# Feed-forward gate and up blocks: three token tiles that fill in turn, or together

## The chip, the cores and the metric

The kernel runs on one core of one Trainium2 chip. The time is the device time of one launch in microseconds (us). Five engines work side by side, each through its own list of instructions, and wait for each other by semaphores: TensorE (PE; its weight loads are listed apart as PEld), VectorE (DVE), ScalarE (ACT), GpSimd (POOL) and SyncE (SP, which issues transfers).

## The reference

It is one step of a two-layer decoder over 1024 prompt tokens and 8 sample tokens, 1032 columns in all, with a model width of 1024. The first layer mixes by a gated recurrence, the second by differential attention; each layer ends in the same feed-forward network, and that is the part the change touches:

```python
def swiglu_ffn(x, w_gate_up, w_down):          # D_FF = 2816
    g, u = jnp.split(x @ w_gate_up, 2, axis=-1)
    return (jax.nn.silu(g) * u) @ w_down
...
x = x + swiglu_ffn(rmsnorm(x, norm_ffn[l]), w_gate_up[l], w_down[l])
```

## The kernel before

Activations lie with features on the 128 partitions: `X` (the residual, `resid` in the profile) is 8 blocks of 128 features by 1032 tokens. The tokens are cut into three tiles of 344 (`NT`, `TS`). Every product of the feed-forward network is made of three matmuls, so that float32 accuracy comes out of a faster operand type: weights and activations are each split into a high and a low part, and high by high, high by low and low by high are summed (`split_product`, L707; its three matmuls are L709, L710 and L711). `XH` and `XL` are `act_hi` and `act_lo` in the profile, `WH` and `WL` are `w_hi` and `w_lo`.

The 2816 hidden features are 22 chunks of 128. For a chunk, TensorE computes a gate block (m = 0) and an up block (m = 1), each over 8 contraction steps k and for three token tiles t: 72 matmuls for a block, 144 for a chunk. The results lie in six PSUM banks, 0 to 2 for the gate and 3 to 5 for up. Two chunks make a pair; its output products (`down`, L791, operands `h_hi` and `h_lo`) are 24 groups of 6 matmuls, 144 again, which go through banks 6 and 7 in turn.

The order on TensorE, in both layers' networks: chunk 0 (`first_slab`, L733, which has k outermost already, and each bank for three matmuls at a time), chunk 1, then ten times {an even chunk, an odd chunk, `down` of the pair before}, and a last `down`. So 21 chunks in each network, 42 in all, go through the lines that the change rewrites (L781 to L789), and 20 times an odd chunk is followed by a `down`. In these lines a token tile's 24 matmuls are issued in one go (`group`, L713, with k innermost), then those of the next tile. Ahead of each tile stands the wait for its bank: for a gate tile that the chunk before has been through the activation (`ffn_silu`), for an up tile that the hidden values of the chunk before are out of their bank (`ffn_h_ready`). Behind the first gate tile stands `retire` (L755): it tells POOL that the weight buffer before this one is free.

VectorE does, in this order: three scalings of the gate tiles (L2021), then for each up tile a scaling (L2024) and the product with the activated gate (L2027); for an odd chunk the 24 additions of the pair's output to the residual follow (L2044, one for each group of `down`), with the low parts of the hidden values (L2033) behind additions 5, 9 and 13. In `down`, group q waits on TensorE for addition q - 2, since there are two banks (`ffn_down_free`, L800):

```python
for t in range(NT):                                            # chunk(c), VectorE
    dve.wait_ge(ffn_gu_full, c * 6 + (F * 6 + t + 4))
    v.tensor_tensor(PS[:, 3 + t, 0:TS], PS[:, 3 + t, 0:TS], RS[:, tile(t)], ALU.mult)
    ...
    v.tensor_tensor(PS[:, 3 + t, 0:TS], SIL[:, tile(t)], PS[:, 3 + t, 0:TS], ALU.mult)
...
chunk(c + 1)
add_pair(j * 2 + u, rest=(c + 1, 1 - u, 1, used))
```

ScalarE applies the activation to the gate tiles (L1554) and casts the products to `h_hi` (L1559). POOL splits each weight slab into its two parts (L668, L672), four instructions each, into two buffers in turn; SP loads the next slab when the stage is free.

Of the kernel before, what the change touches and what calls it, by code (L numbers as in the profile page):

```python
# [35 lines left out]
C = D // P  # L36
# [4 lines left out]
NT = 3  # L41
TS = T // NT
# [38 lines left out]
def build(nc, i, o):  # L81
    ctx = ExitStack()
    with ctx:
# [7 lines left out]
        def place(name, shape, dt=F32):  # L91
            size = int(np.prod(shape[1:])) * (2 if dt == BF16 else 4)
            t = at(name, shape, dt, cursor[0])
            cursor[0] += (size + 31) // 32 * 32
            return t
# [4 lines left out]
        XH = place("act_hi", [P, C, T], F32R)  # L100
        xl_at = cursor[0]
        XL = place("act_lo", [P, C, T], F32R)
# [4 lines left out]
        WH = [place(f"w_hi{s}", [P, SLAB], F32R) for s in range(2)]  # L107
        WL = [place(f"w_lo{s}", [P, SLAB], F32R) for s in range(2)]
# [25 lines left out]
        PS = ctx.enter_context(nc.psum_tensor("ps", [P, 8, 512], F32))  # L134
# [8 lines left out]
        def sem(name):  # L143
            return ctx.enter_context(nc.semaphore(name))
# [23 lines left out]
        ffn_silu = sem("ffn_silu")  # L168
        ffn_prod = sem("ffn_prod")
        ffn_gu_full = sem("ffn_gu_full")  # L170
        ffn_h_ready = sem("ffn_h_ready")
# [134 lines left out]
        def tile(t):  # L306
            return slice(t * TS, (t + 1) * TS)
# [15 lines left out]
        def part(name, shape, dt=F32):  # L323
            t = at(name, shape, dt, w[0])
            w[0] += int(np.prod(shape[1:])) * (2 if dt == BF16 else 4)
            assert w[0] <= arena + 65536
            return t
# [7 lines left out]
        F = part("hg_f", [P, T])  # L335
# [367 lines left out]
        def _(pe):  # L703
# [3 lines left out]
            def split_product(out, wh, wl, xh, xl, first, last):  # L707

                pe.matmul(out, wh, xh, start=first, stop=False)  # L709
                pe.matmul(out, wh, xl, start=False, stop=False)  # L710
                return pe.matmul(out, wl, xh, start=False, stop=last)  # L711

            def group(slot, m, t, bank):  # L713

                wh = WH[slot][:].rearrange("p (k m n) -> p k m n", k=C, m=2)
                wl = WL[slot][:].rearrange("p (k m n) -> p k m n", k=C, m=2)
                for k in range(C):
                    last = split_product(PS[:, bank, 0:TS], wh[:, k, m, :], wl[:, k, m, :],
                                         XH[:, k, tile(t)], XL[:, k, tile(t)], k == 0, k == C - 1)
                return last  # L720
# [12 lines left out]
            def first_slab(ph, slot, signal, before, outs=2, sums_at=None, banks_after=None):  # L733


                wh = WH[slot][:].rearrange("p (k m n) -> p k m n", k=C, m=2)
                wl = WL[slot][:].rearrange("p (k m n) -> p k m n", k=C, m=2)
                for k in range(C):
                    pe.wait_ge(operand_split, hi_before(ph) + k + 1)
                    for m in range(outs):  # L740
                        for t in range(NT):
                            if k == 0 and banks_after:
                                pe.wait_ge(banks_after[0], banks_after[1] + 3 * m + t)
                            last = split_product(PS[:, 3 * m + t, 0:TS], wh[:, k, m, :], wl[:, k, m, :],
                                                 XH[:, k, tile(t)], XL[:, k, tile(t)], k == 0, k == C - 1)
                            if k == C - 1:
                                last.then_inc(signal, 1)
                    if k == 0 and before:
                        retire(*before)
                    if k == sums_at:  # L750
                        norm_sum(ph)
                    elif sums_at and k == sums_at + 1:
                        norm_sum_sample(ph)

            def retire(signal, done):  # L755


                pe.wait_ge(signal, done)
                pe.sem_inc(w_used, 1)  # L759
# [8 lines left out]
            def ffn(ph, n0):  # L768
                F = 0 if ph == "f0" else 2 * NPAIR
                def gate_up(c, slot, n, downs, first=False):  # L770

                    pe.wait_ge(w_split, n + 1 + OPENED)
                    if first and ph == "f0":
                        first_slab("ffn0", slot, ffn_gu_full, (proj_full, 24 + OPENED), sums_at=3, banks_after=(proj_free, 25))
                        return
                    if first:
                        pe.wait_ge(wob_free, 24)
                        pe.wait_ge(d_act, D_ACT["ss"])
                        first_slab("ffn1", slot, ffn_gu_full, None, sums_at=2)
                        return  # L780
                    for m in range(2):  # L781
                        for t in range(NT):

                            pe.wait_ge((ffn_silu, ffn_h_ready)[m], c * 3 + (F * 3 + t - 2))
                            last = group(slot, m, t, 3 * m + t)
                            last.then_inc(ffn_gu_full, 1)
                            if m == 0 and t == 0:
                                pe.wait_ge(ffn_down_full, downs * 24 + F * 12 + OPENED)
                                retire(ffn_gu_full, c * 6 + F * 6)  # L789

                def down(p, par, slot, n, before):  # L791

                    pe.wait_ge(w_split, n + 1 + OPENED)
                    pe.wait_ge(ffn_h_ready, p * 6 + (F * 3 + 6))
                    wh = WH[slot][:].rearrange("p (k n) -> p k n", k=2)
                    wl = WL[slot][:].rearrange("p (k n) -> p k n", k=2)
                    for m in range(C):
                        for t in range(NT):
                            q = 3 * m + t
                            pe.wait_ge(ffn_down_free, p * 24 + (F * 12 + q + 1))  # L800
                            for k in range(2):
                                last = split_product(PS[:, 6 + q % 2, 0:TS], wh[:, k, m * P:(m + 1) * P],
                                                     wl[:, k, m * P:(m + 1) * P], HH[par][:, k, tile(t)],
                                                     HL[par][:, k, tile(t)], k == 0, k == 1)
                            last.then_inc(ffn_down_full, 1)
                            if q == 0:
                                retire(*before)

                gate_up(0, n0 % 2, n0, 0, first=True)
                gate_up(1, (n0 + 1) % 2, n0 + 1, 0)  # L810
                for j in range((NPAIR - 1) // 2):
                    for u in range(2):
                        n = n0 + 2 + 3 * u
                        gate_up(j * 4 + 2 * u + 2, n % 2, j * 6 + n, j * 2 + u)
                        gate_up(j * 4 + 2 * u + 3, (n + 1) % 2, j * 6 + n + 1, j * 2 + u)
                        down(j * 2 + u, u, (n + 2) % 2, j * 6 + n + 2,
                             (ffn_gu_full, j * 24 + (F * 6 + 12 * u + 24)))
                down(NPAIR - 1, (NPAIR - 1) % 2, (n0 + 3 * NPAIR - 1) % 2, n0 + 3 * NPAIR - 1,
                     (ffn_down_full, F * 12 + 24 * (NPAIR - 1) + OPENED))
# [11 lines left out]
            for b in range(NB):  # L831
                pe.wait_ge(chunk_in[b], 16)
                for u in range(2):
# [3 lines left out]
                    for c in range(4):  # L837
                        last = pe.transpose(PS[:, q % 2, c * P:(c + 1) * P], xs[:, b, (4 * u + c) * P:(4 * u + c + 1) * P], ident[:])
# [3 lines left out]
            for c in range(C):  # L842
                last = pe.transpose(PS[:, 0, c * DEC:(c + 1) * DEC], xss[:, c * P:(c + 1) * P], ident[0:DEC, 0:DEC])
# [322 lines left out]
            for m in range(C):  # L1166
                last = pe.transpose(PS[0:DEC, 5 + m // 4, (m % 4) * P:(m % 4 + 1) * P], QS[:, m, :], ident[:])
# [6 lines left out]
            for item in range(AH * NB):  # L1174
                h, n = item // NB, item % NB
# [134 lines left out]
            for b in range(NB + 1):  # L1310
                dst, span = PS[0:P if b < NB else DEC, 3, b:b + 1], slice(b * P, min(T, (b + 1) * P))
                pe.matmul(dst, RS[:, span], ones[:, 0:1], start=True, stop=False)
                last = pe.matmul(dst, SQ[:, (C - 1) % SQN, span], ones[:, 0:1], start=False, stop=True)
# [4 lines left out]
            for u in range(2):  # L1318
                for c in range(4):
                    last = pe.transpose(PS[0:DEC, u, c * P:(c + 1) * P], XL32[:, 4 * u + c, SEQ:T], ident[:])  # L1320
# [1043 lines left out]
```

## Time and profile before

| | us |
|---|---|
| median of 3 runs | 2931.27 |
| lowest and highest of them | 2928.22 and 2931.78 |
| the profiled execution | 2926.66 |
| its span, first to last instruction | 2924.9 |

The profiled execution lies 4.6 us under the median. Its mean granted TensorE clock is 0.978 of full speed. Starts, durations and gaps below are those of this one execution. A matmul's recorded duration (0.32 us) is about twice the distance to the next one's start (0.16 us), because matmuls overlap; the distance between starts, called pitch here, is what counts in a sum.

### The profile page before, as it was taken

How to read it: one execution, taken by the hardware profiler on the slowest of the kernel's cores; microseconds unless marked ns; L12 is line 12 of the kernel's file. 1: busy time of each engine (PE TensorE's matmuls, PEld its weight loads, DVE VectorE, ACT ScalarE, POOL GpSimd, SP SyncE). 2: the span in 40 equal slices, each digit the busy share in tenths (PEclk: the TensorE clock that was granted, in tenths of full speed). 3: DMA queues.
4: the chain of work that ended last, by engine and by line, in shares of the span. 5: the costliest groups of instructions: out<-in, count | busy, mean ns of one | idle time of the engine just before them, and what ended most of it. 6: DMA issues, size and time to landing. Idle time of an engine off the chain costs nothing.

```text
span 2924.9 us, 43391 instructions
## 1 busy us (share of the span) xinstructions
PE 2790.2 (95%) x17613; PEld 2698.3 (92%) x17613; DVE 1240.5 (42%) x2145; ACT 580.5 (20%) x1158; POOL 1080.4 (37%) x938
## 2 busy tenths in 40 slices
PE   4999999989999999999999999976999999999998
PEld 3999999979999999999999887765799999999998
DVE  6244445443533333333361444556543333333335
ACT  4122222221300000000020233345030000000003
POOL 4333333313444334433346313311443443344331
PEclk7999999989999999999999999988999999999999
DMA  3111111131111111111122111145321111111211
GB/s 102 37 45 52 52 52 52 50 105 45 44 44 44 58 44 44 44 53 49 44 89 65 58 40 48 53 139 188 112 58 44 44 45 57 44 44 44 58 44 59
DMA packets 202239, 175.04 MB, mean 60 GB/s; under 512 B 6290, under 2 KB 185093, under 8 KB 202062
## 3 DMA queue, kind: packets, MB, share of 16 engines
q1 hardware_dynamic: 161728, 138.49, 15.3%
q10 hardware_dynamic: 40334, 33.95, 3.6%
q8 instruction: 140, 2.29, 0.3%
q14 instruction: 37, 0.30, 0.0%
HBM read 147.06 MB, written 25.36 MB: 59 GB/s over the span
## 4 chain that ended last, share of the span: by engine, by line
PE 87%; DVE 7%; ACT 2%; DMA 1%; POOL 1%; issue 1%; SPq 0%; ACTq 0%; PEld 0%; DVEq 0%; POOLq 0%; PEldq 0%
PE ps L709 25%; PE ps L711 25%; PE ps L710 25%; PE ps L904 3%; PE ps L1128 2%; PE ps L1148 1%; DMA k_page<-in_cache_k 1%; DVE rstd L1857 1%; DVE k_page L2196 1%; DVE stats L2130 1%; ACT probs L1621 1%; DVE act_lo L1862 1%; DVE act_whole L1814 1%; PE ps L1236 0%; PE ps L937 0%
## 5 line engine op out<-in xcount | busy, mean ns | idle before, releaser
L709 PE MATMUL ps<-act_hi,w_hi 128*128 128x344 f32 (+2 forms) x3808 | 1244.1, 327 | 30.2 <-DVE act_lo L1840 15.0
L711 PE MATMUL ps<-act_hi,w_lo 128*128 128x344 f32 (+2 forms) x3808 | 1221.4, 321 | 0.0
L710 PE MATMUL ps<-act_lo,w_hi 128*128 128x344 f32 (+2 forms) x3808 | 1221.4, 321 | 0.0
L668 POOL TENSOR_TENSOR w_hi<-w_stage,ones 128x512 fp32r<-128x512 f32 (+1 forms) x412 | 429.1, 1072 | 1382.8 <-PEq L759 1306.7
L709 PEld LDWEIGHTS ps<-act_hi,w_hi 128*128 128x128 f32 x3808 | 719.4, 189 | 46.9 <-issue 32.5
L710 PEld LDWEIGHTS ps<-act_lo,w_hi 128*128 128x128 f32 x3808 | 719.4, 189 | 3.8 <-issue 2.0
L711 PEld LDWEIGHTS ps<-act_hi,w_lo 128*128 128x128 f32 x3808 | 719.1, 189 | 0.0
L672 POOL TENSOR_TENSOR w_lo<-w_stage,w_hi 128x512 fp32r<-128x512 f32 (+1 forms) x412 | 540.0, 1342 | 8.1
L2044 DVE TENSOR_TENSOR resid<-resid,ps 128x344 f32<-128x344 f32 x528 | 269.9, 513 | 188.8 <-PE ps L711 188.5
L709 PE MATMUL ps<-h_hi,w_hi 128*128 128x344 f32 x1056 | 339.2, 321 | 2.6 <-DVE resid L2044 2.6
L710 PE MATMUL ps<-h_lo,w_hi 128*128 128x344 f32 x1056 | 337.1, 319 | 0.0
L711 PE MATMUL ps<-h_hi,w_lo 128*128 128x344 f32 x1056 | 337.1, 319 | 0.0
L2021 DVE TENSOR_TENSOR ps<-ps,rstd 128x344 f32<-128x344 f32 x132 | 68.9, 524 | 393.7 <-PE ps L711 393.7
L2024 DVE TENSOR_TENSOR ps<-ps,rstd 128x344 f32<-128x344 f32 x132 | 69.2, 524 | 363.3 <-PE ps L711 363.3
L1554 ACT ACTIVATE silu_gate<-ps 128x344 f32<-128x344 f32 x132 | 60.3, 458 | 810.1 <-DVE ps L2021 810.1
L709 PEld LDWEIGHTS ps<-h_hi,w_hi 128*128 128x128 f32 x1056 | 198.4, 188 | 5.5 <-DVE resid L2044 5.1
L711 PEld LDWEIGHTS ps<-h_hi,w_lo 128*128 128x128 f32 x1056 | 198.7, 188 | 0.0
L710 PEld LDWEIGHTS ps<-h_lo,w_hi 128*128 128x128 f32 x1056 | 198.5, 188 | 0.0
L1559 ACT CAST h_hi<-ps 128x344 fp32r<-128x344 f32 x132 | 58.9, 446 | 445.9 <-DVE ps L2027 445.9
L904 PEld LDWEIGHTS ps<-hg_q,hg_k 128*128 128x128 f32 x896 | 108.5, 194 | 8.0 <-DVE hg_k L1929 8.0
L904 PE MATMUL ps<-hg_q,hg_k 128*128 128x64 f32 x896 | 108.2, 274 | 7.7 <-DVE hg_k L1929 7.7
L685 POOL TENSOR_TENSOR state_sample<-state_sample,hg_f 128x1024 f32<-128x1024 f32 x8 | 17.1, 2141 | 234.9 <-DMA state_sample<-in_state_hgrn 204.7
(279 smaller groups left out, 2225.3 us busy)
## 6 DMA issues: line engine op xcount, KB each, us to landing
w_stage<-in_w_gate_up SPq DMA_DIRECT2D x88, 512.0 KB, 4.9
w_stage<-in_w_down SPq DMA_DIRECT2D x44, 512.0 KB, 3.9
w_stage<-in_w_in_a SPq DMA_DIRECT2D x32, 512.0 KB, 5.2
w_stage<-in_w_kv SPq DMA_DIRECT2D x16, 512.0 KB, 4.3
k_page<-in_cache_k SPq DMA_DIRECT2D x16, 512.0 KB, 4.4
v_page<-in_cache_v SPq DMA_DIRECT2D x16, 512.0 KB, 6.3
w_stage<-in_w_out_b SPq DMA_DIRECT2D x12, 512.0 KB, 4.6
x_spill<-resid ACTq DMA_DIRECT2D x8, 516.0 KB, 2.9
```

The costliest lines, as they stand in the source:

```text
L668: last = g.tensor_tensor(hi[:, part], WST[:, part], ones[:, 0:1].to_broadcast([P, quarter]), ALU.mult)
L672: last = g.tensor_tensor(lo[:, part], WST[:, part], hi[:, part], ALU.subtract)
L709: pe.matmul(out, wh, xh, start=first, stop=False)
L710: pe.matmul(out, wh, xl, start=False, stop=False)
L711: return pe.matmul(out, wl, xh, start=False, stop=last)
L904: last = pe.matmul(PS[:, 3 + l % 2, c * 64:(c + 1) * 64], K[h % 2][:, c * P:(c + 1) * P], q[:, c, :, 1, :], start=True, stop=True)
L1128: last = pe.matmul(PS[:, bank + k0 // 512, 0:k1 - k0], QA[:, 2 * h + c, n * P:(n + 1) * P], KTB[h % 2][:, c, k0:k1], start=True, stop=True)
L1554: a.activation(SIL[:, tile(t)], PS[:, t, 0:TS], ACT.Silu).then_inc(ffn_silu, 1)
L1559: a.copy(HH[par][:, k, tile(t)], PS[:, 3 + t, 0:TS]).then_inc(ffn_hh, 1)
L2021: v.tensor_tensor(PS[:, t, 0:TS], PS[:, t, 0:TS], RS[:, tile(t)], ALU.mult).then_inc(ffn_gscaled, 1)
L2024: v.tensor_tensor(PS[:, 3 + t, 0:TS], PS[:, 3 + t, 0:TS], RS[:, tile(t)], ALU.mult).then_inc(ffn_uscaled, 1)
L2044: v.tensor_tensor(X[:, m, tile(t)], X[:, m, tile(t)], PS[:, 6 + q % 2, 0:TS], ALU.add).then_inc(ffn_down_free, 1)
```

## The change

Inside a block, the loop over the token tiles goes from the outside to the inside. For each contraction step k and each of the three products, the same stationary weights are used for the three token tiles one after the other, each tile in its own bank. The number of matmuls, their shapes and operands stay the same; the three waits for the banks stand ahead of the first three matmuls of a block; the three completions stand at its last three matmuls; `retire` stands behind the third contraction step of the gate block.

```diff
-                    for m in range(2):
-                        for t in range(NT):
-
-                            pe.wait_ge((ffn_silu, ffn_h_ready)[m], c * 3 + (F * 3 + t - 2))
-                            last = group(slot, m, t, 3 * m + t)
-                            last.then_inc(ffn_gu_full, 1)
-                            if m == 0 and t == 0:
+                    wh = WH[slot][:].rearrange("p (k m n) -> p k m n", k=C, m=2)
+                    wl = WL[slot][:].rearrange("p (k m n) -> p k m n", k=C, m=2)
+                    for m in range(2):
+                        for k in range(C):
+                            for weights, x in ((wh, XH), (wh, XL), (wl, XH)):
+                                for t in range(NT):
+                                    start, stop = k == 0 and weights is wh and x is XH, k == C - 1 and weights is wl
+                                    if start:
+                                        pe.wait_ge((ffn_silu, ffn_h_ready)[m], c * 3 + (F * 3 + t - 2))
+                                    last = pe.matmul(PS[:, 3 * m + t, 0:TS], weights[:, k, m, :], x[:, k, tile(t)], start=start, stop=stop)
+                                    if stop:
+                                        last.then_inc(ffn_gu_full, 1)
+                            if m == 0 and k == 2:
                                 pe.wait_ge(ffn_down_full, downs * 24 + F * 12 + OPENED)
                                 retire(ffn_gu_full, c * 6 + F * 6)
```

## Rows read from the trace of the kernel before

**Rows 1.** The page: its head and the two TensorE lines of engine shares.
```profile
span 2924.9 us, 43391 instructions
...
PE 2790.2 (95%) x17613; PEld 2698.3 (92%) x17613; DVE 1240.5 (42%) x2145; ACT 580.5 (20%) x1158; POOL 1080.4 (37%) x938
```

**Rows 2.** Windows view: two chunks and one down, in each of the two networks.
```profile
core 0: us, PE busy (x) PEld busy (x) DVE busy (x) ACT busy (x) POOL busy (x), PEclk, DMA share, GB/s
871.40:939.40 68.00, 68.00 (x434) 67.98 (x433) 24.20 (x48) 5.43 (x12) 27.22 (x24) 1.00 0.16 47
2264.60:2332.60 68.00, 68.00 (x434) 67.98 (x434) 24.19 (x48) 5.42 (x12) 27.23 (x24) 1.00 0.16 47
```

**Rows 3.** Timeline, PE: starts of two chunks, the down behind them, the next chunk.
```profile
start us, us, engine line op out<-in xcount [idle before <-releaser]
871.45 0.32 PE L709 MATMUL ps<-act_hi,w_hi 128*128 128x344 f32 x1
...
916.62 0.32 PE L711 MATMUL ps<-act_hi,w_lo 128*128 128x344 f32 x1
916.77 0.32 PE L709 MATMUL ps<-h_hi,w_hi 128*128 128x344 f32 x1
...
918.67 0.32 PE L709 MATMUL ps<-h_hi,w_hi 128*128 128x344 f32 x1
...
939.45 0.32 PE L709 MATMUL ps<-act_hi,w_hi 128*128 128x344 f32 x1
```

**Rows 4.** Chain that ended last, window 2264.6:2332.6, shares by line.
```profile
by line: PE ps L710 33.5%; PE ps L709 33.4%; PE ps L711 33.3%
```

**Rows 5.** Groups by line, shapes apart, whole span: weight loads of the act operands.
```profile
L709 PEld LDWEIGHTS ps<-act_hi,w_hi 128*128 128x128 f32 x3808 | 719.4, 189 | 46.9 <-issue 32.5 <-DVE act_lo L1840 9.7 <-POOL w_lo L672 2.7
L710 PEld LDWEIGHTS ps<-act_lo,w_hi 128*128 128x128 f32 x3808 | 719.4, 189 | 3.8 <-issue 2.0
```

**Rows 6.** Timeline, PE: first and last of 192 matmuls of 264 columns in a row.
```profile
2119.41 0.28 PE L709 MATMUL ps<-act_hi,w_hi 128*128 128x264 f32 x1
...
2142.52 0.29 PE L711 MATMUL ps<-act_hi,w_lo_x 128*128 128x264 f32 x1
```

**Rows 7.** Timeline, PE: six matmuls with one stationary tile, three banks in turn.
```profile
177.07 1.90 PE L870 MATMUL ps<-rstd,ones 128*128 128x344 f32 x6
```

**Rows 8.** Timeline, DVE: from an odd chunk's last up tile into the additions.
```profile
916.98 0.52 DVE L2024 TENSOR_TENSOR ps<-ps,rstd 128x344 f32<-128x344 f32 x1 [2.71 <-PE ps L711]
917.53 0.52 DVE L2027 TENSOR_TENSOR ps<-silu_gate,ps 128x344 f32<-128x344 f32 x1
917.99 0.51 DVE L2044 TENSOR_TENSOR resid<-resid,ps 128x344 f32<-128x344 f32 x1
918.87 0.51 DVE L2044 TENSOR_TENSOR resid<-resid,ps 128x344 f32<-128x344 f32 x1 [0.37 <-PE ps L711]
```

**Rows 9.** Timeline, DVE, ACT, PE: chunk 0's tiles end close together, chunk 1 begins.
```profile
778.68 1.40 DVE L2021 TENSOR_TENSOR ps<-ps,rstd 128x344 f32<-128x344 f32 x3 [12.98 <-PE ps L711]
779.24 1.33 ACT L1554 ACTIVATE silu_gate<-ps 128x344 f32<-128x344 f32 x3 [2.90 <-DVE ps L2021]
780.03 0.52 DVE L2024 TENSOR_TENSOR ps<-ps,rstd 128x344 f32<-128x344 f32 x1
...
780.77 0.32 PE L709 MATMUL ps<-act_hi,w_hi 128*128 128x344 f32 x1
...
782.55 0.52 DVE L2027 TENSOR_TENSOR ps<-silu_gate,ps 128x344 f32<-128x344 f32 x1
782.98 1.35 DVE L2033 TENSOR_TENSOR h_lo<-ps,h_hi 128x344 fp32r<-128x344 f32 x3
```

**Rows 10.** Timeline, DVE and PE: a late addition in the last down of a network.
```profile
1496.51 0.32 PE L711 MATMUL ps<-h_hi,w_lo 128*128 128x344 f32 x1
1496.55 0.93 DVE L2044 TENSOR_TENSOR resid<-resid,ps 128x344 f32<-128x344 f32 x2
1497.11 0.43 PE L709 MATMUL ps<-h_hi,w_hi 128*128 128x344 f32 x1 [0.29 <-DVE resid L2044]
1497.38 0.32 PE L710 MATMUL ps<-h_lo,w_hi 128*128 128x344 f32 x1
```

**Rows 11.** Timeline, POOL: the splits of two slabs.
```profile
872.61 4.04 POOL L668 TENSOR_TENSOR w_hi<-w_stage,ones 128x512 fp32r<-128x512 f32 x4 [14.29 <-PEq L759]
876.73 5.03 POOL L672 TENSOR_TENSOR w_lo<-w_stage,w_hi 128x512 fp32r<-128x512 f32 x4
895.27 4.04 POOL L668 TENSOR_TENSOR w_hi<-w_stage,ones 128x512 fp32r<-128x512 f32 x4 [13.52 <-PEq L759]
```

**Rows 12.** Windows view: a stretch with an idle TensorE, and one at the low clock.
```profile
716.00:720.00 4.00, 0.93 (x7) 0.68 (x6) 3.97 (x5) 0.82 (x1) 4.00 (x2) 1.00 0.00 0
766.20:769.50 3.30, 3.30 (x6) 1.54 (x5) 0.00 (x0) 0.30 (x1) 3.30 (x4) 0.50 0.00 0
```

## Prediction

> **What bounds the kernel now.** I read the page first: TensorE is busy in 95% of the span, and no other engine in more than 42% [rows 1]. A matmul's recorded busy time overlaps the next one's, so I then asked for a stretch that the change rewrites, two chunks and the `down` behind them, in both networks: TensorE is busy in 68.00 of 68.00 us at full clock [rows 2], and the chain that ended last consists of its three matmul lines alone [rows 4]. Nothing else is late there. So two things can move the time: the pitch of the matmuls, and any new gap.
>
> The pitch comes from first starts. From 871.45 to 916.77 lie 288 matmuls of two chunks: 45.32 us, 157.4 ns each. From 916.77 to 939.45 lie the 144 of `down`: 22.68 us, 157.5 ns [rows 3]. A block of 72 takes 11.33 us, a chunk 22.7 us.
>
> **The matmuls themselves.** The change rewrites 42 chunks of 144, that is 6048 matmuls. It removes none and adds none, and each still brings its own weight load: before, L709 and L710 already use the same stationary tile one after the other, and both have 3808 loads [rows 5]. What changes is how often the stationary tile and the bank change.
>
> Stationary tile: L709 is followed by a load of the same tile, L710 and L711 by one of another. If a repeat were cheaper, L709 would have the smaller share of the chain; the shares are 33.4, 33.5 and 33.3% [rows 4]. A tenth of a percent of 68 us over 144 matmuls is 0.5 ns, so I take 0 with ±0.5 ns. That there is little to free shows in the columns too: 191 pitches of 264 columns take 23.11 us, 121.0 ns each [rows 6]; 80 columns more cost 36.4 ns, so 344 columns at that slope are 156.5 ns, and about 1 ns of the pitch is left that does not follow the columns.
>
> Here the Trainium skill speaks for the change: "TensorE: Matmul & The Clock Gate", section Part 2, "What happens when you issue a matmul", says that weights typically stay put across many matmuls, so that one load can serve several. The trace disagrees for this code: one load for each matmul [rows 5]. What the rule would give is worked out from rows at the rival *Faster*.
>
> Bank: a chunk changes it every 24 matmuls, `down` every 6, at 157.4 and 157.5 ns [rows 3]. The eighth of a change more per matmul costs 0.1 ns at most, within the 0.07 ns that a reading error of 0.01 us makes of 144; so a change of bank costs 0 to 0.8 ns. Now nearly every matmul changes it: 0 to 5 us over 6048. I take 0 and keep the 5 us, and 3 us either way for the stationary tile.
>
> **The waits at a block's start.** All three banks must be free within the first three matmuls instead of 24 apart. A gate block waits for the activation of the chunk before, whose gate tiles will now be complete a whole up block (11.33 us) earlier; three scalings and three activations on tiles that come together take 1.9 us from the first scaling's start [rows 9]. An up block waits for the hidden values of the chunk before; from the first up scaling to the last low part 4.3 us [rows 9] against 11.33 us of gate block. Both cost nothing. If an up block's cover were gone, it would be 4.3 us a time. Behind chunk 0 the cover is thin: its activations end at 780.57 and chunk 1 begins at 780.77 [rows 9]; a miss would be under 1 us, twice.
>
> **Retire** moves from behind 24 to behind 27 matmuls, at most 0.47 us later. On POOL the next split is queued behind it; POOL had been idle for 13.52 and 14.29 us before it [rows 11], and 9.1 us of splitting fit a 22.7 us slab with that to spare. SP's load of the next slab waits for that split, not for TensorE. Nothing; without cover it would be 42 × 0.47 = 20 us.
>
> **The end of the up block is where it costs.** Before, an odd chunk's up tiles were complete 3.8 us apart, and VectorE had two of them done when the third came. At the end only one scaling and one product stood ahead of addition 0: the last up matmul starts at 916.62, the scaling at 916.98, the product at 917.53, addition 0 at 917.99, and it ends at 918.50. Group 2 of `down` needs that bank and starts at 918.67 [rows 3, 8], which is 12 pitches behind the first `down` matmul at 916.77: just in time, no gap.
>
> After the change the three tiles end with the last three matmuls. Let E be the start of `down`. Tile 0's last matmul starts 3 pitches before E, at E - 0.47, and its scaling 0.36 later (916.98 - 916.62), at E - 0.11. From there six operations stand ahead of addition 0. Chunk 0 shows them back to back: 780.03 for the first scaling, 782.55 for the third product, 2.52 us [rows 9]. From a product to addition 0 it is 0.46 us (917.53 to 917.99) [rows 8]. So addition 0 starts at E - 0.11 + 2.52 + 0.46 = E + 2.87.
>
> How TensorE picks up after a late addition is seen in the last `down` of the first network [rows 10]: the addition starts at 1496.55, the waiting matmul at 1497.11 (0.56 later), and the one behind it 0.27 us after that instead of 0.16, so 0.11 more. The group is effectively running from 0.67 us after the addition's start: E + 3.54. It was due at E + 12 × 0.1575 = E + 1.89. The gap is 1.65 us.
>
> It is paid once for each odd chunk with a `down` behind it: 20 × 1.65 = 33 us. It isn't given back: TensorE has no slack in the 68 us, and group 3's addition (0.44 us behind addition 0) is in time. An even chunk's end costs nothing, since what follows it on TensorE is a gate block that needs only activations. Bounds of the gap: 1.54 us without the slow restart (0.11 less), 1.97 us if the first scaling waits for all three tiles (2 pitches more); 31 to 39 us.
>
> The Trainium skill has a rule against the change: "Perfetto Trace Analysis", section "Optimizing Tensor Performance", part "Matmuls", wants matmul groups to rotate through banks so that the evacuation of one overlaps the next group's matmuls. The trace shows that overlap before (four of the six operations were done under matmuls [rows 8]); taken to the letter, its loss would lay 2.98 us bare behind each of 42 chunks, 125 us. By the rows the loss is open only where `down` follows, and there for 1.65 us, since TensorE has two more groups to do and other banks everywhere else.
>
> **Sum.** 2926.66 + 33 = 2959.7 us for the profiled execution. The median lies 4.6 us higher; I add the same 33 us: 2964 us.
>
> **The rivals.** *Nothing happens* (2931 us, within 0.2%, which is 6 us and about what a measurement of this kernel can tell): the additions would have to go ahead in spite of the six operations. VectorE takes its list in order and had 0.17 us to spare before (918.50 to 918.67) [rows 3, 8], so this needs an error in my reading of the order. 4%.
>
> *Faster*: three matmuls in a row with one stationary tile run closer together. The trace has six in a row with one tile and three banks in turn [rows 7]: the last record is 0.45 us long, so five pitches are 1.45 us, 0.29 us each. That is a full-precision operand; if one reads it as two passes of 0.145 us (no row shows that), a pass is 12.5 ns shorter than our pitch. Two of three matmuls follow a repeat: 4032 × 12.5 ns = 50 us saved, less 33: 2914 us. It decides for faster from 33 us / 6048 = 5.5 ns a matmul. Against it stand the equal shares [rows 4] and the 1 ns that is left beside the columns [rows 6]. 5%.
>
> *The clock falls in the new gaps*: at 766.2 the granted clock is 0.5, the level of 1.2 GHz, for 3.3 us behind a stretch in which TensorE waited for a norm [rows 12]. Each such fall costs 1.65 us of full-speed work, 20 of them 33 us more: 2997 us. Against it: between 716 and 720 us TensorE worked for 0.93 of 4.00 us and the clock stayed at 1.0 [rows 12], a far longer gap than 1.65 us. 6%.
>
> *The alternating banks cost more than the bound above*, say 2.5 ns a matmul: 15 us, 2979 us. 5%.
>
> **How the numbers follow.** The forecast has 80%, with 31 to 39 us for the gap, -3 to +8 us for the pitch and ±2 us between executions (2928.22 to 2931.78 before). That is 2957 to 2980; I set the range from 2952 to 2982, which takes in the last rival too and leaves out at most 2 in 10. Slower by over 0.2%: forecast, clock and banks, 91%; within 0.2%: 4%; faster: 5%.
>
> **What would show it.** In the changed profile: 20 gaps of about 1.6 us on TensorE at the third group of `down` (L709 with h operands), put down to DVE resid L2044, and 33 us in all; six DVE operations back to back ahead of addition 0; the pair's window at 69.7 instead of 68.0 us; the act pitch still at 157.4 ns; full clock in those windows. A pitch under 152 ns, or gaps at the gate or up blocks' starts, would prove it wrong.

## The result, and the profile after

The changed kernel takes 2963.47 us (median of 4 runs, 2961.93 to 2967.34), the kernel before 2930.38 us (4 runs, 2928.22 to 2931.78). The ratio is 1.0118, with a 95% interval from 1.0105 to 1.0130: the change costs 33 us. The forecast was 2964 us.

The profiled execution has a span of 2965.6 us. It is the slowest of the four, 3.9 us over their median, while that of before (2926.66 us) lay 3.7 us under the median just given; so the two spans differ by 40.7 us, and the comparison of stretches below is safer than that of spans. The page's lines for the groups that matter (its columns: idle time before the group, and what ended it, stand last):

```profile
span 2965.6 us, 43391 instructions
...
PE 2801.2 (94%) x17613; PEld 2707.1 (91%) x17613; DVE 1222.2 (41%) x2145; ACT 576.3 (19%) x1158; POOL 1081.0 (36%) x938
...
L709 PE MATMUL ps<-h_hi,w_hi 128*128 128x344 f32 x1056 | 341.5, 323 | 29.4 <-DVE resid L2050 29.4
...
L790 PE MATMUL ps<-act_lo,w_hi 128*128 128x344 f32 x2016 | 427.8, 320 | 0.0
L790 PE MATMUL ps<-act_hi,w_hi 128*128 128x344 f32 x2016 | 427.7, 320 | 0.0
L790 PE MATMUL ps<-act_hi,w_lo 128*128 128x344 f32 x2016 | 425.5, 319 | 0.0
```

L790 is the changed loop: three times 2016 matmuls, 6048, as counted. They are never kept waiting (idle 0.0). What waits is `down`: ahead of its first products TensorE sat idle for 29.4 us in all, each time for an addition (L2050 here, L2044 before). Before, it was 2.6 us, in the two last `down`s, and that wait is still there:

```profile
L709 PE MATMUL ps<-h_hi,w_hi 128*128 128x344 f32 x1056 | 339.2, 321 | 2.6 <-DVE resid L2044 2.6
```

The other 26.8 us are twenty times 1.34. There are still as many weight loads as matmuls, 17613 [rows 1, 5].

The windows view over the same stretch as [rows 2], two chunks and a `down` (from the first matmul of an even chunk to that of the next):

```profile
core 0: us, PE busy (x) PEld busy (x) DVE busy (x) ACT busy (x) POOL busy (x), PEclk, DMA share, GB/s
874.70:944.45 69.75, 68.41 (x434) 68.12 (x433) 23.28 (x48) 5.29 (x12) 27.27 (x24) 1.00 0.15 46
2288.30:2358.00 69.70, 68.33 (x433) 68.04 (x433) 23.31 (x48) 5.13 (x12) 27.25 (x24) 1.00 0.16 46
```

The stretch is 1.75 us longer than the 68.00 us of before, TensorE is idle for 1.34 us of it, and the clock stays at 1.00. Twenty such stretches make 35 us. The timeline shows where:

```profile
start us, us, engine line op out<-in xcount [idle before <-releaser]
874.71 0.48 PE L790 MATMUL ps<-act_hi,w_hi 128*128 128x344 f32 x2
...
919.71 0.63 PE L790 MATMUL ps<-act_hi,w_lo 128*128 128x344 f32 x3
920.18 0.32 PE L709 MATMUL ps<-h_hi,w_hi 128*128 128x344 f32 x1
...
921.91 0.32 PE L711 MATMUL ps<-h_hi,w_lo 128*128 128x344 f32 x1
923.58 0.43 PE L709 MATMUL ps<-h_hi,w_hi 128*128 128x344 f32 x1 [1.34 <-DVE resid L2050]
923.84 0.32 PE L710 MATMUL ps<-h_lo,w_hi 128*128 128x344 f32 x1
```

and beside it VectorE:

```profile
920.07 0.52 DVE L2030 TENSOR_TENSOR ps<-ps,rstd 128x344 f32<-128x344 f32 x1 [10.00 <-PE ps L790]
920.62 0.52 DVE L2033 TENSOR_TENSOR ps<-silu_gate,ps 128x344 f32<-128x344 f32 x1
921.05 0.52 DVE L2030 TENSOR_TENSOR ps<-ps,rstd 128x344 f32<-128x344 f32 x1
921.60 0.52 DVE L2033 TENSOR_TENSOR ps<-silu_gate,ps 128x344 f32<-128x344 f32 x1
922.03 0.52 DVE L2030 TENSOR_TENSOR ps<-ps,rstd 128x344 f32<-128x344 f32 x1
922.59 0.52 DVE L2033 TENSOR_TENSOR ps<-silu_gate,ps 128x344 f32<-128x344 f32 x1
923.02 0.93 DVE L2050 TENSOR_TENSOR resid<-resid,ps 128x344 f32<-128x344 f32 x2
```

VectorE has nothing to do for 10.00 us, then gets all three up tiles at once and does its six operations back to back. In [rows 8] two of them stood between the last tile and addition 0; now addition 0 starts 2.84 us behind the first `down` matmul (923.02 - 920.18) instead of 1.22 (917.99 - 916.77). The third group of `down` starts at 923.58 and not at 922.07, where it was due; with the slow restart (0.26 us to the next matmul, 0.10 more than usual) the gap is worth 1.61 us.

### The profile page after: what moved, and what is told of

It reads as the page before. It is cut to its first block, busy times and chain, and to the rows that moved or that the text cites. A ratio compares the mean times of both kernels' runs of the same rounds, so it can differ in the third digit from the quotient of the medians.

```text
span 2965.6 us, 43391 instructions
## 1 busy us (share of the span) xinstructions
PE 2801.2 (94%) x17613; PEld 2707.1 (91%) x17613; DVE 1222.2 (41%) x2145; ACT 576.3 (19%) x1158; POOL 1081.0 (36%) x938
## 4 chain that ended last, share of the span: by engine, by line
PE 85%; DVE 8%; issue 2%; ACT 2%; POOL 1%; DMA 1%; SPq 0%; ACTq 0%; DVEq 0%; PEld 0%; POOLq 0%; PEldq 0%
PE ps L790 32%; PE ps L709 14%; PE ps L711 13%; PE ps L710 13%; PE ps L910 3%; PE ps L1134 2%; PE ps L1154 1%; DVE ps L2030 1%; DVE rstd L1863 1%; DMA k_page<-in_cache_k 1%; DVE k_page L2202 1%; DVE stats L2136 1%; ACT probs L1627 1%; DVE resid L2050 1%; DVE act_lo L1868 1%
## 5 line engine op out<-in xcount | busy, mean ns | idle before, releaser
L709 PE MATMUL ps<-act_hi,w_hi 128*128 128x344 f32 (+2 forms) x1792 | 601.9, 336 | 29.1 <-DVE act_lo L1846 13.8
L710 PE MATMUL ps<-act_lo,w_hi 128*128 128x344 f32 (+2 forms) x1792 | 580.5, 324 | 0.0
L711 PE MATMUL ps<-act_hi,w_lo 128*128 128x344 f32 (+2 forms) x1792 | 580.4, 324 | 0.0
L790 PE MATMUL ps<-act_lo,w_hi 128*128 128x344 f32 x2016 | 427.8, 320 | 0.0
L790 PE MATMUL ps<-act_hi,w_hi 128*128 128x344 f32 x2016 | 427.7, 320 | 0.0
L790 PE MATMUL ps<-act_hi,w_lo 128*128 128x344 f32 x2016 | 425.5, 319 | 0.0
L709 PEld LDWEIGHTS ps<-act_hi,w_hi 128*128 128x128 f32 x1792 | 343.6, 192 | 45.2 <-issue 32.2
L709 PE MATMUL ps<-h_hi,w_hi 128*128 128x344 f32 x1056 | 341.5, 323 | 29.4 <-DVE resid L2050 29.4
L2050 DVE TENSOR_TENSOR resid<-resid,ps 128x344 f32<-128x344 f32 x528 | 268.1, 512 | 190.4 <-PE ps L711 190.1
L710 PEld LDWEIGHTS ps<-act_lo,w_hi 128*128 128x128 f32 x1792 | 343.4, 192 | 3.5 <-issue 1.7
L711 PEld LDWEIGHTS ps<-act_hi,w_lo 128*128 128x128 f32 x1792 | 342.9, 191 | 0.0
L790 PEld LDWEIGHTS ps<-act_lo,w_hi 128*128 128x128 f32 x2016 | 341.1, 189 | 0.0
L790 PEld LDWEIGHTS ps<-act_hi,w_hi 128*128 128x128 f32 x2016 | 339.2, 188 | 0.0
L790 PEld LDWEIGHTS ps<-act_hi,w_lo 128*128 128x128 f32 x2016 | 335.8, 188 | 0.0
L2030 DVE TENSOR_TENSOR ps<-ps,rstd 128x344 f32<-128x344 f32 x132 | 68.6, 520 | 419.8 <-PE ps L790 419.8
L2027 DVE TENSOR_TENSOR ps<-ps,rstd 128x344 f32<-128x344 f32 x132 | 60.4, 518 | 387.6 <-PE ps L790 360.4
```

The lines of the kernel that those rows point to most:

```text
L790: last = pe.matmul(PS[:, 3 * m + t, 0:TS], weights[:, k, m, :], x[:, k, tile(t)], start=start, stop=stop)
L2027: v.tensor_tensor(PS[:, t, 0:TS], PS[:, t, 0:TS], RS[:, tile(t)], ALU.mult).then_inc(ffn_gscaled, 1)
L2050: v.tensor_tensor(X[:, m, tile(t)], X[:, m, tile(t)], PS[:, 6 + q % 2, 0:TS], ALU.add).then_inc(ffn_down_free, 1)
```

## Experiments

The theory: the whole loss is VectorE's queue at the end of an odd chunk's up block. The rivals put it into the matmuls (alternating banks, repeated weights) or into the waits at the blocks' starts. Each run has runs of the kernel before beside it: the first four below have a median of 2928.9 us (21 runs), the second try of the delay and the last run 2928.96 (15 runs), the two between them 2930.78 (7 runs). `...` marks lines left out.

**The changed order everywhere but there** (the up block of an odd chunk keeps the old one).

```diff
+                        if m == 1 and c % 2 == 1:
+                            for t in range(NT):
+                                pe.wait_ge((ffn_silu, ffn_h_ready)[m], c * 3 + (F * 3 + t - 2))
+                                group(slot, m, t, 3 * m + t).then_inc(ffn_gu_full, 1)
...
+                            continue
                         for k in range(C):
                             for weights, x in ((wh, XH), (wh, XL), (wl, XH)):
```

> The changed order everywhere except in the up block of odd chunks (22 of 84 blocks keep the old order). Theory (VectorE's six operations ahead of addition 0, before down only): no gap in down, and only the pitch of the 4464 changed matmuls, 0.5 ns more each, is left: 2932 to 2933 us against 2930 before. Rival (the cost lies in the alternating banks or in the waits at the blocks' starts, in proportion to the changed blocks): 62/84 of 33 us, 2954 us.

Measured: 2933.49 us (11 runs), ratio 1.0015 (1.0006 to 1.0024). 62 of 84 blocks are changed, and the loss is 4.6 us instead of 33. Over the whole run the first products of `down` wait 2.6 us, as before the change. The windows view of a stretch of 68 us shows TensorE without a gap:

```profile
871.00:939.00 68.00, 68.00 (x433) 67.98 (x433) 23.48 (x49) 5.28 (x12) 27.27 (x24) 1.00 0.16 47
```

**The changed order there alone** (the condition the other way round: old order if `m == 0 or c % 2 == 0`).

> The changed order in the up block of odd chunks alone (22 of 84 blocks). Theory: the whole loss, 20 gaps of 1.6 us at the third group of down, 2963 us. Rival (cost in proportion to the changed blocks): 22/84 of 33 us, 2939 us.

Measured: 2961.0 us, ratio 1.0113 (1.0098 to 1.0129). A quarter of the blocks brings the whole loss. One even and one odd chunk with `down`:

```profile
872.87:942.51 69.64, 68.30 (x434) 68.01 (x433) 23.89 (x48) 5.43 (x12) 27.21 (x24) 1.00 0.15 46
```

So the blocks' starts and the banks are not where the 33 us are. It could still be that this block's matmul order, and not VectorE's queue, holds `down` up. The next two runs change the one without the other.

**VectorE's order changed, the matmul order of the change kept.** `chunk` is cut into its three gate scalings (`gates`) and each up tile's scaling and product.

```diff
-                        chunk(c + 1)
-                        add_pair(j * 2 + u, rest=(c + 1, 1 - u, 1, used))
+                        gates(c + 1)
+                        up_scale(c + 1, 0)
+                        up_product(c + 1, 0)
+                        add_pair(j * 2 + u, rest=(c + 1, 1 - u, 1, used), between=c + 1)
...
                                             ALU.add).then_inc(ffn_down_free, 1)
+                            if between is not None and q < 4:
+                                (up_scale, up_product)[q % 2](between, 1 + q // 2)
```

> The changed matmul order kept whole; on VectorE only the first up tile's two operations stand ahead of addition 0, and the other four are put one behind each of additions 0 to 3. Theory: addition 0 starts at E + 1.15 (when its group is complete) instead of E + 2.87 and ends ahead of E + 1.89, so no gap of 1.6 us; what is left is 0.5 ns on 6048 matmuls: 2933 us, at most 2937 if one of the additions 1 to 3 is some 0.2 us late. Rival (the tiles' common end or the banks cost TensorE itself): 2963 us as before the reordering.

Measured: 2933.16 us (11 runs), ratio 1.0013 (1.0004 to 1.0022). VectorE's timeline has the additions (L2062) between the up operations (L2032, L2038); below it TensorE's, at the third group of `down`:

```profile
916.79 0.53 DVE L2032 TENSOR_TENSOR ps<-ps,rstd 128x344 f32<-128x344 f32 x1 [9.99 <-PE ps L790]
917.35 0.52 DVE L2038 TENSOR_TENSOR ps<-silu_gate,ps 128x344 f32<-128x344 f32 x1
918.13 0.51 DVE L2062 TENSOR_TENSOR resid<-resid,ps 128x344 f32<-128x344 f32 x1 [0.26 <-PE ps L711]
918.56 0.52 DVE L2032 TENSOR_TENSOR ps<-ps,rstd 128x344 f32<-128x344 f32 x1
919.00 0.51 DVE L2062 TENSOR_TENSOR resid<-resid,ps 128x344 f32<-128x344 f32 x1
...
918.64 0.32 PE L711 MATMUL ps<-h_hi,w_lo 128*128 128x344 f32 x1
918.80 0.32 PE L709 MATMUL ps<-h_hi,w_hi 128*128 128x344 f32 x1
```

Addition 0 ends at 918.64, and the group that needs it starts at 918.80 without a gap. All six operations are still done, four of them behind an addition that TensorE waits for.

**VectorE delayed, the old matmul order kept.** The first try put three spare products between the odd chunk and addition 0 of the kernel before:

```diff
                         chunk(c + 1)
+                        for d in range(3):
+                            dve.wait_ge(spare_done, j * 6 + ((30 if F else 0) + 3 * u + d + 1))
+                            v.tensor_tensor(SPARE[:], RS[:, tile(0)], RS[:, tile(1)], ALU.mult).then_inc(spare_done, 1)
                         add_pair(j * 2 + u, rest=(c + 1, 1 - u, 1, used))
...
```

> The kernel before, with its old matmul order, and three more operations of 0.55 us each (a product into a spare tile, each waiting for the one before) on VectorE between an odd chunk and addition 0. They move addition 0 from E + 1.22 to E + 2.87, the place that the change gave it. Theory: the same 20 gaps of 1.65 us with the old matmul order, 2963 us, pitch of the act matmuls 157.4 ns. Rival (down absorbs a late addition, and the loss comes from the matmul order): 2930 us.

Measured: 3012.8 us, ratio 1.0280 (1.0264 to 1.0296), far over both. The delay was not the one intended: the three took 3.17 us and not 1.65, and the gap on TensorE became 2.78 us (the additions are L2046 here):

```profile
924.64 3.17 DVE L2073 TENSOR_TENSOR spare<-rstd 128x344 f32<-128x344 f32 x3
927.74 0.92 DVE L2046 TENSOR_TENSOR resid<-resid,ps 128x344 f32<-128x344 f32 x2
...
925.19 0.32 PE L713 MATMUL ps<-h_hi,w_lo 128*128 128x344 f32 x1
928.29 0.66 PE L711 MATMUL ps<-h_hi,w_hi 128*128 128x344 f32 x1 [2.78 <-DVE resid L2046]
```

and behind 12 of the 20 gaps the granted clock fell to 0.5 for 3.4 us (once for twice that), as in this window:

```profile
927.80:931.10 3.30, 2.81 (x10) 2.81 (x11) 1.37 (x4) 0.00 (x0) 3.22 (x3) 0.50 0.00 0
```

A pitch of 3.10 us in place of 0.16, and 0.11 for the restart, are 3.05 us a gap, 61 us in 20. In the feed-forward loops of this execution, from chunk 1 to the last `down`, 78.6 us were lost, so the twelve low stretches cost the other 17.6: 1.3 to 1.6 us each, and 2.8 the long one. The rest of the 84 us by which the median is longer lies outside these loops and is not explained. The run says that a late addition isn't absorbed; its size says nothing on the change, so it was repeated with operations of the right kind:

```diff
-                            v.tensor_tensor(SPARE[:], RS[:, tile(0)], RS[:, tile(1)], ALU.mult).then_inc(spare_done, 1)
+                            v.tensor_tensor(PS[:, 0, 0:TS], PS[:, 0, 0:TS], RS[:, tile(0)], ALU.mult).then_inc(spare_done, 1)
```

> The kernel before, with its old matmul order, and between an odd chunk and addition 0 three more operations of the kind that the change piles up there: the scaling of gate tile 0, whose bank is no longer read, done again three times, each waiting for the one before (0.55 us apart). They take one operand from PSUM, unlike the spare products of the run e5_before_delayed, which took 1.06 us each. Addition 0 moves from E + 1.22 to E + 2.87. Theory: 20 gaps of 1.65 us, clock unbroken at 1.0, 2963 us with the act pitch still at 157.4 ns. Rival (the loss comes from the matmul order itself): 2930 us.

Measured: 2961.6 us, ratio 1.0113 (1.0098 to 1.0129). The old matmul order with VectorE's queue made as long as in the change loses what the change loses, while a stretch of two chunks ahead of the first `down` still takes 68.00 us, as before. The three operations, the gap (a pitch of 1.55 us, 922.71 to 924.26) and the stretch:

```profile
922.16 1.64 DVE L2072 TENSOR_TENSOR ps<-ps,rstd 128x344 f32<-128x344 f32 x3
923.70 0.92 DVE L2045 TENSOR_TENSOR resid<-resid,ps 128x344 f32<-128x344 f32 x2
...
922.71 0.32 PE L712 MATMUL ps<-h_hi,w_lo 128*128 128x344 f32 x1
924.26 0.43 PE L710 MATMUL ps<-h_hi,w_hi 128*128 128x344 f32 x1 [1.24 <-DVE resid L2045]
...
875.64:945.17 69.53, 68.29 (x435) 68.00 (x433) 25.56 (x51) 5.44 (x12) 27.23 (x24) 1.00 0.16 46
```

**Half the crowding.** With the three products inside the token loop the tiles end 0.47 us apart instead of 0.16 (the edit is shown against the changed kernel):

```diff
-                            for weights, x in ((wh, XH), (wh, XL), (wl, XH)):
-                                for t in range(NT):
...
+                            for t in range(NT):
...
+                                last = split_product(PS[:, 3 * m + t, 0:TS], wh[:, k, m, :], wl[:, k, m, :],
+                                                     XH[:, k, tile(t)], XL[:, k, tile(t)], k == 0, k == C - 1)
...
```

> k outermost, then the token tile, then the three products (the order of the first slab), in all 42 chunks: a bank is kept for three matmuls, and the three tiles end 0.47 us apart instead of 0.16. Theory, with the same sum: tile 0's last matmul starts 7 pitches ahead of down, its scaling at E - 0.74, addition 0 at E + 2.24, the third group effectively at E + 2.91 instead of E + 1.89: gap 1.02 us, 20 of them 20 us, 2951 us. Rival (any order in which the banks fill together costs the same): 2963 us.

Measured: 2945.31 us, ratio 1.0056 (1.0039 to 1.0073): 14.5 us of loss, where 20 were expected. The gap is as expected: the pitch at the third group is 1.04 us (918.95 to 919.99) instead of 0.16, with 0.11 for the restart 0.99 us, against 1.02.

```profile
872.10 0.32 PE L709 MATMUL ps<-act_hi,w_hi 128*128 128x344 f32 x1
...
917.22 0.32 PE L709 MATMUL ps<-h_hi,w_hi 128*128 128x344 f32 x1
...
918.95 0.32 PE L711 MATMUL ps<-h_hi,w_lo 128*128 128x344 f32 x1
919.99 0.43 PE L709 MATMUL ps<-h_hi,w_hi 128*128 128x344 f32 x1 [0.71 <-DVE resid L2049]
```

What was not expected is the pitch: 45.12 us (872.10 to 917.22) for 288 matmuls are 156.7 ns, against 157.4 before. 0.7 ns on 6048 matmuls are 4 us, and 20 - 4 = 16 us is within the interval (11 to 21 us).

**Weights that repeat less often.** The changed kernel's own pitch is 45.47 us (874.71 to 920.18) for 288, 157.9 ns, so 0.5 ns more than before. To see whether the repeated stationary tile has a share in it, the three products were dealt to the tiles in rotation, banks as in the change. Two of the three products use the high part of the weights. So in the change the high part stays for six matmuls and the low part for three, and 7 of 9 matmuls repeat the stationary tile of the one ahead; in the rotation 3 of 9 do, as in the kernel before:

```diff
-                            for weights, x in ((wh, XH), (wh, XL), (wl, XH)):
-                                for t in range(NT):
+                            products = ((wh, XH), (wl, XH), (wh, XL))
+                            for r in range(3):
+                                for t in range(NT):
+                                    weights, x = products[(r + t) % 3]
...
```

> As the changed kernel, but the three products are dealt to the three tiles in rotation, so that the stationary tile changes at nearly every matmul as well as the bank. One look, for the pitch of the act matmuls (157.37 ns before, 157.87 changed). Theory (a repeated stationary tile frees nothing; the 0.5 ns are the bank's): pitch 157.8 to 158.0, gaps of 1.6 us as in the changed kernel. Rival (repeating the stationary tile saves a little, hidden by a dearer bank change): pitch above 158.5 ns.

The expectation says that the tile changes at nearly every matmul; by this count it does at 6 of 9. Measured: 2968.49 us (one run).

```profile
875.54 0.32 PE L792 MATMUL ps<-act_hi,w_hi 128*128 128x344 f32 x1
875.70 0.32 PE L792 MATMUL ps<-act_hi,w_lo 128*128 128x344 f32 x1
...
921.01 0.32 PE L709 MATMUL ps<-h_hi,w_hi 128*128 128x344 f32 x1
```

45.47 us again, 157.9 ns. More than that: averaged over the three chunks ahead of the first `down` of each network, the pitch at each of the nine places of a contraction step is the same in both runs to 0.1 ns, though it goes from 155.5 to 160.7 ns over the nine and the weights stand in another order. Repeating the stationary tile brings nothing here, neither gain nor loss; what the two runs share, the sequence of token tiles and banks, carries the 0.5 ns.

**The two better halves together**: k, token tile, product (156.7 ns), and VectorE's order with the additions in between.

> The order k, token tile, product (as in e3_products_inside) together with VectorE's order of e4_vector_order. Theory: no gap in down, and the pitch of 156.65 ns that e3 showed, 0.7 ns less than before on 6048 matmuls: 4 us below the kernel before, 2926 us. Rival (the shorter pitch of e3 was given back by something else, or came from its gaps): 2930 us or more.

Measured: 2927.03 us (11 runs) beside 2928.96 us before, ratio 0.9996 (0.9987 to 1.0005). The pitch of 156.7 ns is there (870.96 to 916.08 for 288) and `down` has no gap:

```profile
870.96 0.32 PE L709 MATMUL ps<-act_hi,w_hi 128*128 128x344 f32 x1
...
916.08 0.32 PE L709 MATMUL ps<-h_hi,w_hi 128*128 128x344 f32 x1
...
870.00:938.00 68.00, 68.00 (x436) 67.98 (x435) 23.42 (x48) 5.43 (x12) 27.25 (x24) 1.00 0.16 47
```

The 4 us are at the edge of what the medians can tell, and the interval holds no change too. Against the changed kernel it is 36 us faster, each taken beside its own runs of the kernel before; against the one before, the whole kernel is not shown to be faster.

**The loops alone.** The timeline of each profiled execution gives the time from the start of chunk 1's first matmul to the start of the last matmul of the last `down`, here summed over the two networks:

| run | us in the loops | more than before |
|---|---|---|
| before | 1455.3 | |
| changed | 1490.5 | 35.2 |
| changed, except there | 1457.7 | 2.4 |
| changed there alone | 1488.4 | 33.1 |
| VectorE's order changed | 1458.4 | 3.1 |
| VectorE delayed, first try | 1533.9 | 78.6 |
| VectorE delayed, second try | 1485.5 | 30.2 |
| half the crowding | 1470.7 | 15.4 |
| weights that repeat less often | 1490.5 | 35.2 |
| the two better halves | 1451.1 | -4.2 |

The rest of the span, which no edit touches, is 1469.6 to 1476.6 us in these ten executions. That spread blurs the few microseconds of pitch in the whole time; in the loops they stand clear, the 4 us of the last run too. It is one execution each, but the changed kernel and the rotation, whose pitches are equal, agree to 0.01 us.

## Why the prediction was right

*What bounds the kernel.* TensorE without slack in these stretches: every microsecond of gap came out in the time (20 gaps of 1.61 us and 3 us of pitch are 35 us; the loops took 35.2 us more, and the medians differ by 33).

*The gap.* Addition 0 was forecast at E + 2.87 and came at E + 2.84; the first up scaling at E - 0.11 came at E - 0.11 (920.07 against 920.18); the gap, 1.65 us, was 1.61. The duration of the crowd came from chunk 0, the one place where the kernel before already had all tiles ending close together [rows 9], and the restart from the last `down`, where additions were already late at times [rows 10]. Both transferred to a few hundredths of a microsecond. That it is paid for odd chunks alone, and that the six operations and not the banks are the cause, is shown by the pairs of runs that change the one without the other.

*The matmuls.* Forecast 0, with 0 to 5 us for the banks and 3 us either way for the stationary tile. Measured +0.5 ns on 6048, 3 us, by the tiles' and banks' sequence; the stationary tile's share is 0, as the equal shares of the chain had said [rows 4]. So the sign "the act pitch still at 157.4 ns" did not come quite true, but the range had room for it. The rival *Faster* had its count wrong: 7 of 9 matmuls follow a repeat after the change, 4704 of 6048, and 2016 did before, so at its price it would have won 2688 × 12.5 ns = 34 us, about what the gaps cost, and not the 50 us of its sum. The measured pitch rules it out either way.

*The waits at the blocks' starts and `retire`.* No idle time stands before any L790 group, and the run with 62 of 84 changed blocks has no gap. They cost nothing.

*The rivals.* The clock did not fall in the gaps of 1.34 us; the run with gaps of 2.78 us shows that the mechanism exists. Its price was forecast at 1.65 us a fall and measured there at 1.3 to 1.6: the low stretch is as long as assumed, but TensorE stood idle for the first 0.5 us of the one shown. The rule of the Trainium skill that groups should rotate through banks so that one's evacuation overlaps the next's matmuls ("Perfetto Trace Analysis", "Optimizing Tensor Performance") named the right loss. The size followed from what TensorE had to do meanwhile: two more groups of `down` hid 1.9 us of it, and a gate block all of it.

One thing was luckier than it looks: that forecast and measurement agree to 1 us. The 33 us of the forecast are the gaps alone, which came to 32.2; the 3 us of pitch were put at nothing, and the difference of the medians, 33.1 us, has an interval of 31 to 38. The two profiled executions differ by 40.7 us, of which the loops explain 35.2; the other 5.5 lie outside, where the change touches nothing.

## What to carry to other kernels

Before tiles are made to finish together, look at what the engine that empties them has queued behind that work, and what the producer needs next from the same queue. Three tiles that ended 3.8 us apart were emptied for free; ended together, they put three microseconds of work in front of the one operation that released the next bank, on an engine that had been idle for ten. The cure is in the queue's order: the operation that the bottleneck waits for goes ahead of those for which nobody waits yet. A saving of weight loads has to be in the instruction list (the number of loads, and the pitch of the matmuls) before it is counted.

## What the runs showed of the hardware

The pitch of the same matmul depended on the order of token tiles and banks by 1.2 ns: 156.7 ns with three matmuls to a bank, 157.4 with 24, 157.9 with one. It isn't monotone in the number of bank changes, and what sets it was not settled; the weights' order isn't it.

VectorE's product of two operands from SBUF took 0.62 to 1.24 us (median 1.24) for 344 columns in the first delayed run, against 0.52 for the scaling of the same size, with one operand from PSUM, in the second. That scaling also writes to PSUM; the additions, which write to SBUF and read one operand from PSUM, took 0.51. POOL was splitting a slab beside it, and its four instructions took 4.86 us together (POOL's timeline of that run), where 4.04 us were usual [rows 11]:

```profile
923.86 4.86 POOL L670 TENSOR_TENSOR w_hi<-w_stage,ones 128x512 fp32r<-128x512 f32 x4 [12.76 <-PEq L761]
```

The Trainium skill, "SBUF — State Buffer", section "Who interferes with whom", says that a VectorE instruction with two SBUF inputs contends with a GpSimd instruction that reads SBUF, because its second input comes through a read port that the two share. Both numbers agree with that, though no run here was made to separate it.

TensorE idle for 1.34 us at a time left the clock at 1.0 in all 20 cases; idle for 2.78 us, with the same matmuls around it, it was followed by the 0.5 level (1.2 GHz) in 12 of 20.
